# Expert gate and the left half of down as tiles of 4 KB rows, the gate as one job in two PSUM banks

## The chip, the core and the metric

One core of a Trainium2 chip runs the whole program as a single launch. The metric is the device time of that core in microseconds (us). Engines: PE is TensorE (matmuls; PEld its weight loads), DVE is VectorE, ACT is ScalarE, POOL is GpSimd, SP is SyncE, which here only issues loads and stores. Data moves on 16 DMA engines, which all queues share. PSUM has eight banks of 512 float32 columns; `acc` takes four of them (`accs` 0 to 3), `X` the other four.

## What is computed

A decoder trunk of two layers on 256 tokens of width 2048. Layer 0 has attention and a dense SwiGLU, layer 1 attention and an expert SwiGLU (8 experts, 2 for each token, inner width 1024); one RMSNorm ends it. The part that matters here:

```python
def swiglu(h, wg, wu, wd):
    return (jax.nn.silu(h @ wg) * (h @ wu)) @ wd

def moe_swiglu(h, router_w, wg, wu, wd):
    ...
    for e in range(N_EXPERTS):
        y = y + gates[:, e:e + 1] * swiglu(tokens, wg[e], wu[e], wd[e])
    return y.reshape(b, s, d)
```

For each expert `wg` and `wu` are 2048 x 1024 and `wd` is 1024 x 2048, all float32: 8 MB each, 24 MB an expert, read once from HBM.

## The kernel before

**Units and splits.** All weights go through one stream. A *tile* is 1 MB in SBUF (128 partitions x 8 KB); `raw` holds four of them. A tile is two *units* of 128 x 1024 values. Each unit is split into a high and a low part for float32 precision: ACT copies it to `w_hi` (`split_hi`, line 592, the instruction of line 603), DVE subtracts to get `w_lo` (`split_lo`, line 887, instruction of line 893), and PE does three products for each 512 columns (high x high, high x low, low x high), six matmuls a unit in the expert stage (`pass_products`, line 1671, matmuls of lines 1677 to 1679). `w_hi` and `w_lo` have four slots, and ACT waits by `used` until PE is done with the unit four before. Each engine's loop runs over the units; in iteration u ACT and DVE first split unit u + 3 (`LEAD`) and then do whatever else belongs to u, each strictly in this order.

**Loads.** SP issues a tile's load (line 383) as soon as both units of the tile four before have their low parts. A gate or up tile takes 512 rows of the matrix and 512 of its 1024 columns, so a row of the transfer is 2 KB, and a unit holds two chunks of 128 rows for one bank (`load_wide`, line 386). A down tile is 512 rows by 512 of the 2048 columns, 2 KB rows as well.

**A pass** is one expert's 128 token slots, 48 units: gate half 0 (units 0 to 7), up half 0 (8 to 15), gate half 1 (16 to 23), up half 1 (24 to 31), down (32 to 47: columns 0 and 1 interleaved in 32 to 39, then column 2, then 3). Each of the four gate and up jobs fills one bank. After a gate half, silu is made by hand: ACT Exp of the bank (line 846, iteration 7 or 23), DVE's bound of the result (line 1332, the same iteration), ACT Ln (line 851, two iterations later) and Exp (line 855, three later), then on DVE two correcting steps (lines 1337 and 1341, four and five later) and the product with the bank (line 1346, right after). When the up half is done, DVE makes the hidden values (`hid`, line 1353); PE turns them (line 1714, iterations 17 and 33), ACT and DVE split them (lines 858 and 1358). In between DVE makes the slot pick of the next pass (line 1278), and PE the slot products. In the down units ACT copies each finished column block to `y_out` (line 867), POOL stores it to DRAM (line 551), and POOL gathers the tokens of the next pass (line 541), which PE turns (line 1668) and ACT and DVE split (lines 830 and 1300).

**The end.** After the last pass POOL waits for the store of column 2, then issues twelve indirect loads that bring every token's rows back (line 570); DVE adds them, and a last norm multiplies by `final_norm` (line 1384), which SP loads in two halves into `qT` and `kT` (line 437) before the expert passes begin.

The order of the instructions is fixed by the loops; the semaphores `free[0]` and `free[1]` hand the banks back to PE.

## Time and profile before

| | |
|---|---|
| median of 3 runs | 2337.15 us (2335.81 to 2337.19) |
| the profiled execution | 2332.12 us |
| its span | 2330.5 us, mean granted clock 0.985 |
| busy: PE, PEld | 2244.1 us (96%), 1830.2 us (79%) |
| busy: DVE, ACT, POOL | 1563.3 us (67%), 1239.3 us (53%), 383.4 us (16%) |
| moved by DMA | 525.46 MB, mean 225 GB/s over the span |

The profile is of one execution, which lies 5.0 us under the median of the runs. Busy shares are means over stages that differ: the attention and the dense stage fill some three quarters of the span, the expert passes the rest. Matmuls overlap, so that a busy PE is not a PE at its peak; its waits are read better from PEld, whose idle time before an instruction is given with what ended it.

### The profile page before, as it was taken

To read this page: it belongs to the slowest core of one execution; us is meant where nothing else is said; L and a number is where in the kernel's file an instruction comes from. 1 tells how busy PE (TensorE), PEld (TensorE's weight loads), DVE (VectorE), ACT (ScalarE), POOL (GpSimd) and SP (SyncE) were. 2 spreads that over 40 slices of the span, in tenths; PEclk is the share of its full clock that TensorE was granted. 3 is DMA by queue.
4 is the path that set the end of the run, shared out by engine and by line. 5 is a ranking of instruction groups with operands and counts; after the bars stand their busy time and mean duration, and the time that the engine had idled before them with its cause. 6 is when DMAs were issued, how large, how long until landed. Compare 5 with 4: busy or idle time off the path is not lost.

```text
span 2330.5 us, 29151 instructions
## 1 busy us (share of the span) xinstructions
PE 2244.1 (96%) x10281; PEld 1830.2 (79%) x10281; DVE 1563.3 (67%) x1712; ACT 1239.3 (53%) x1529; POOL 383.4 (16%) x209
## 2 busy tenths in 40 slices
PE   7999999999999999999999999999979999999994
PEld 5888788888888888888877888877758777777773
DVE  4466675666655566666554457666769999989996
ACT  4445454454444344444444445444547777777774
POOL 2121212222222222222212121121200000000002
PEclk9999999999999999999999999999979999999997
DMA  6454535555555655555554445444669999999996
GB/s 225 159 169 156 181 127 182 170 174 198 183 195 180 201 192 185 196 195 183 181 180 162 163 146 179 154 172 163 215 236 378 375 373 387 379 378 374 373 383 220
DMA packets 261545, 525.46 MB, mean 225 GB/s; under 512 B 15044, under 2 KB 15144, under 8 KB 259944
## 3 DMA queue, kind: packets, MB, share of 16 engines
q1 hardware_dynamic: 248832, 497.33, 61.3%
q0 software_dynamic: 6256, 27.00, 3.1%
q10 hardware_dynamic: 6392, 0.25, 0.2%
q8 instruction: 43, 0.70, 0.1%
q14 instruction: 22, 0.18, 0.0%
HBM read 511.96 MB, written 15.73 MB: 226 GB/s over the span
## 4 chain that ended last, share of the span: by engine, by line
PE 77%; DVE 7%; DMA 7%; issue 4%; ACT 4%; POOL 1%; ACTq 0%; DVEq 0%; SPq 0%; POOLq 0%
PE acc L1399 20%; PE acc L1401 20%; PE acc L1400 20%; PE acc L1677 3%; PE acc L1679 3%; PE acc L1678 3%; DVE w_lo L893 3%; DMA raw<-in_moe_w_gate 2%; ACT w_hi L603 2%; DMA raw<-in_moe_w_up 2%; DMA raw<-in_moe_w_down 1%; PE X L1507 1%; PE X L1416 1%; PE X L1427 0%; PE X L1525 0%
## 5 line engine op out<-in xcount | busy, mean ns | idle before, releaser
L893 DVE TENSOR_TENSOR w_lo<-raw,w_hi 128x1024 fp32r<-128x1024 f32 x801 | 995.6, 1263 | 534.4 <-ACT w_hi L603 532.7
L603 ACT ACTIVATE w_hi<-raw 128x1024 fp32r<-128x1024 f32 x939 | 977.3, 1057 | 663.7 <-PE acc L1401 554.6
L1399 PE MATMUL acc<-w_hi,a_hi 128*128 128x512 f32 x1600 | 631.6, 395 | 8.6 <-POOL w_lo L510 4.7
L1401 PE MATMUL acc<-w_hi,a_lo 128*128 128x512 f32 x1600 | 625.3, 391 | 0.0
L1400 PE MATMUL acc<-w_lo,a_hi 128*128 128x512 f32 x1600 | 624.5, 390 | 0.0
L510 POOL TENSOR_TENSOR w_lo<-raw,w_hi 128x1024 fp32r<-128x1024 f32 x138 | 336.0, 2435 | 1333.8 <-ACT w_hi L603 1023.3
L1399 PEld LDWEIGHTS acc<-w_hi,a_hi 128*128 128x128 f32 x1600 | 301.7, 189 | 73.0 <-issue 6.8
L1401 PEld LDWEIGHTS acc<-w_hi,a_lo 128*128 128x128 f32 x1600 | 301.1, 188 | 63.9
L1400 PEld LDWEIGHTS acc<-w_lo,a_hi 128*128 128x128 f32 x1600 | 301.6, 188 | 60.3
L1677 PE MATMUL acc<-w_hi,a_hi 128*128 128x512 f32 x768 | 310.7, 405 | 8.9 <-DVE w_lo L893 7.9
L1679 PE MATMUL acc<-w_hi,a_lo 128*128 128x512 f32 x768 | 301.1, 392 | 0.0
L1678 PE MATMUL acc<-w_lo,a_hi 128*128 128x512 f32 x768 | 300.4, 391 | 0.0
L1399 PE MATMUL acc<-w_hi,o_hi 128*128 128x512 f32 x608 | 239.9, 395 | 2.4 <-DVE o_lo L1165 2.4
L1401 PE MATMUL acc<-w_hi,o_lo 128*128 128x512 f32 x608 | 237.6, 391 | 0.0
L1400 PE MATMUL acc<-w_lo,o_hi 128*128 128x512 f32 x608 | 237.3, 390 | 0.0
L1677 PEld LDWEIGHTS acc<-w_hi,a_hi 128*128 128x128 f32 x768 | 144.7, 188 | 55.3 <-DVE w_lo L893 26.2
L1679 PEld LDWEIGHTS acc<-w_hi,a_lo 128*128 128x128 f32 x768 | 144.6, 188 | 32.1
L1678 PEld LDWEIGHTS acc<-w_lo,a_hi 128*128 128x128 f32 x768 | 144.9, 189 | 26.2
L1399 PEld LDWEIGHTS acc<-w_hi,o_hi 128*128 128x128 f32 x608 | 114.6, 188 | 26.8 <-DVE o_lo L1165 2.6
L1401 PEld LDWEIGHTS acc<-w_hi,o_lo 128*128 128x128 f32 x608 | 114.5, 188 | 24.2
L1400 PEld LDWEIGHTS acc<-w_lo,o_hi 128*128 128x128 f32 x608 | 114.6, 188 | 23.1
L541 POOL DMA_INDIRECT scr<-tokens_dram,slot_token x9 | 9.6, 1072 | 420.6 <-DVE slot_token L1294 420.6
(225 smaller groups left out, 1404.7 us busy)
## 6 DMA issues: line engine op xcount, KB each, us to landing
raw<-in_w_in SPq DMA_DIRECT2D x112, 1024.0 KB, 4.9
raw<-in_moe_w_gate SPq DMA_DIRECT2D x64, 1024.0 KB, 7.1
raw<-in_moe_w_up SPq DMA_DIRECT2D x64, 1024.0 KB, 5.7
raw<-in_moe_w_down SPq DMA_DIRECT2D x64, 1024.0 KB, 5.6
raw<-in_dense_w_gate SPq DMA_DIRECT2D x44, 1024.0 KB, 5.0
raw<-in_dense_w_up SPq DMA_DIRECT2D x44, 1024.0 KB, 5.0
raw<-in_dense_w_down SPq DMA_DIRECT2D x44, 1024.0 KB, 5.1
raw<-in_w_out SPq DMA_DIRECT2D x32, 1024.0 KB, 5.1
```

The source lines that it names most:

```text
L510: nc.gpsimd.tensor_tensor(w_lo[:, u % SPLIT_SLOTS], raw[:, (u // TILE_UNITS) % RAW_SLOTS, u % TILE_UNITS], w_hi[:, u % SPLIT_SLOTS].bitcas ...
L541: pool.indirect_dma_start(x_rows[:], None, tokens_dram[:], bass.IndirectOffsetOnAxis(slot_token[:, 0:1], 0))\
L603: nc.scalar.activation(w_hi[:, slot], raw[:, tile % RAW_SLOTS, u % TILE_UNITS], ACT.Copy)\
L893: nc.vector.tensor_tensor(w_lo[:, slot], raw[:, (u // TILE_UNITS) % RAW_SLOTS, u % TILE_UNITS], w_hi[:, slot].bitcast(F32), ALU.subtract). ...
L1399: nc.tensor.matmul(dst, hi, w_hi[:, slot, c], start=first and c == 0, stop=False)
L1400: nc.tensor.matmul(dst, hi, w_lo[:, slot, c], start=False, stop=False)
L1401: ins = nc.tensor.matmul(dst, lo, w_hi[:, slot, c], start=False, stop=last and c == UNIT_CHUNKS - 1)
L1416: ins = nc.tensor.transpose(X[:, bank, at:at + P], h[:, b, col:col + P], ident[:])
L1507: ins = nc.tensor.transpose(X[:, 2 * n + hd // 2, at:at + P], v[:, b, hd * P:(hd + 1) * P], ident[:])
L1677: nc.tensor.matmul(dst, hi, w_hi[:, slot, c], start=first and c == 0, stop=False)
L1678: nc.tensor.matmul(dst, hi, w_lo[:, slot, c], start=False, stop=False)
L1679: ins = nc.tensor.matmul(dst, lo, w_hi[:, slot, c], start=False, stop=last and c == UNIT_CHUNKS - 1)
```

## The change

The gate's tiles become 256 full rows of 4 KB (`load_rows`), each unit 128 rows by all 1024 columns. A gate unit then has one chunk of rows for two banks: `wide_products` fills `accs` 0 and 1 over units 0 to 15. Exp, bound, Ln, Exp, the two steps and the silu product run once on 1024 columns, at units 15, 16, 17, 18, 19, 20 and 20; the scratch of Ln and Exp is `qT`. Up half 0 is units 16 to 23 in bank 2, up half 1 units 24 to 31 in bank 3. Of down, columns 0 and 1 come in four tiles of 4 KB rows (units 32 to 39, both banks at once), then columns 2 and 3 as before. Columns 0 and 1 of y are copied in one instruction at unit 39. `final_norm` is loaded once, whole, into a slot of `raw` behind the last weight tile. SP increments a semaphore before each load of a pass. The parts left out below are the bank waits of the other branches, the hidden values of each half, and the units of the pick.

```diff
-    down_units = [(c, k) for cs in ((0, 1),) for k0 in (0, 2) for c in cs for k in (k0, k0 + 1)]
-    down_units += [(c, k) for c in range(2, NCOL) for k in range(HALVES * DOWN_UNITS)]
-    PASS_UNITS = DOWN0 + len(down_units)
+    UP0, UP1, DOWN23 = CH, CH + UP_UNITS, DOWN0 + F_EXP // P
+    down_units = [(c, k) for c in range(2, NCOL) for k in range(HALVES * DOWN_UNITS)]
+    PASS_UNITS = DOWN23 + len(down_units)
     PASS_TILES = PASS_UNITS // TILE_UNITS
-    down_end = {DOWN0 + n: c for n, (c, k) in enumerate(down_units) if k == HALVES * DOWN_UNITS - 1}
+    assert UP1 + UP_UNITS == DOWN0 and HALVES == 2 and NCOL == 4
+    EXP_AT, BOUND_AT, LN_AT, GUESS_AT, STEP_AT, SILU_AT = UP0 - 1, UP0, UP0 + 1, UP0 + 2, (UP0 + 3, UP0 + 4), UP0 + 4
+    hid_at = {UP1 - 1: 0, DOWN0 - 1: 1}
+    y_at = {DOWN23 - 1: (0, 2), DOWN23 + 3: (2, 3), PASS_UNITS - 1: (3, 4)}
+    pick_made, pick_moved = UP1 + 2, UP1 + 3
     slots_at, slots_read = DOWN0 - 2, DOWN0
-    turn_x_at = {DOWN0 + 8: 0, DOWN0 + 10: 1, DOWN0 + 12: 2, PASS_UNITS - 2: 3}
-    turn_at = {2 * UP_UNITS + 1: 0, DOWN0 + 1: 1}
+    turn_x_at = {DOWN23 + 2 * n: n for n in range(NCOL)}
+    turn_at = {UP1 + 1: 0, DOWN0 + 1: 1}
...
-        silu1, hid1 = nat[:, 2, 0], nat[:, 3, 0]
+        silu1 = nat[:, 2].rearrange("p b n -> p (b n)")
+        hid1 = nat[:, 3]
...
+        FIN_SLOT = 2
+        fin = raw[:, (M0 // TILE_UNITS + FIN_SLOT) % RAW_SLOTS].rearrange("p u c n -> p (u c n)")
...
-                    load_wide(tile, wg[0], slice(0, COLS))
-                    tile += CH // GC
-                    sp_.wait_ge(rows_out, 16 * NCOL)
-                    for half, t in enumerate(fin):
-                        sp_.dma_start(t, final_norm.rearrange("(a n) -> a n", a=1)[:, half * (D // 2):(half + 1) * (D // 2)]
-                                      .broadcast_to([P, D // 2])).then_inc(fin_in, 16)
+                    def load_rows(tile, src, per=0, i=None):
+                        slot = tile % RAW_SLOTS
+                        low_ready(sp_, TILE_UNITS * (tile - RAW_SLOTS) + TILE_UNITS - 1, TILE_UNITS * per, i)
+                        sp_.sem_inc(slot_may, 1)
+                        sp_.dma_start(raw[:, slot].rearrange("p u c n -> p u (c n)"),
+                                      src.rearrange("(u p) n -> p u n", p=P)).then_inc(loaded[slot], 16)
+                    ROWS = TILE_UNITS * P
+                    AHEAD = CH // TILE_UNITS // 2
+                    for t in range(AHEAD):
+                        load_rows(tile + t, wg[0][t * ROWS:(t + 1) * ROWS, :])
+                    tile += AHEAD
                     sp_.wait_ge(table_ready, 1)
...
                     def after_gate(e, i):
                         t = tile
+                        for r in range(AHEAD, 2 * AHEAD):
+                            load_rows(t, wg[e][r * ROWS:(r + 1) * ROWS, :], PASS_TILES, i)
+                            t += 1
                         for half in range(HALVES):
-                            col = slice(half * COLS, (half + 1) * COLS)
-                            if half:
-                                load_wide(t, wg[e], col, PASS_TILES, i)
-                                t += CH // GC
-                            load_wide(t, wu[e], col, PASS_TILES, i)
+                            load_wide(t, wu[e], slice(half * COLS, (half + 1) * COLS), PASS_TILES, i)
                             t += CH // GC
+                        for r in range(F_EXP // ROWS):
+                            load_rows(t, wd[e][r * ROWS:(r + 1) * ROWS, 0:2 * COLS], PASS_TILES, i)
+                            t += 1
                         for n, (c, k) in enumerate(down_units):
...
+                    low_ready(sp_, TILE_UNITS * (t + FIN_SLOT - RAW_SLOTS) + TILE_UNITS - 1, PASS_UNITS, passes - 1)
+                    sp_.dma_start(fin, final_norm.rearrange("(a n) -> a n", a=1).broadcast_to([P, D])).then_inc(fin_in, 16)
...
                 for u in range(PASS_UNITS):
                     split_hi(M0 + u + LEAD, PASS_UNITS, i)
-                    if u < DOWN0 and u % (2 * UP_UNITS) == UP_UNITS - 1:
-                        half = u // (2 * UP_UNITS)
+                    if u == EXP_AT:
                         act.wait_ge(used, lin(M0 + u + 1, PASS_UNITS, i))
                         act.wait_ge(slot_ready, i + 1)
-                        act.wait_ge(free[0], lin(ffn_uses[1] - 2 + 3 * half, 4, i))
-                        nc.scalar.activation(eg[:, 0], accs[:, 2 * half], ACT.Exp, scale=slot_nrr).then_inc(g_exp, 1)
-                    if u < DOWN0 and u % (2 * UP_UNITS) == UP_UNITS + 1:
-                        half = u // (2 * UP_UNITS)
-                        act.wait_ge(e_bounded, lin(half + 1, HALVES, i))
-                        nc.scalar.activation(eg[:, 1], eg[:, 0], ACT.Ln, bias=1.0).then_inc(e_ln, 1)
-                    if u < DOWN0 and u % (2 * UP_UNITS) == UP_UNITS + 2:
-                        half = u // (2 * UP_UNITS)
-                        act.wait_ge(e_ln, lin(half + 1, HALVES, i))
-                        nc.scalar.activation(eg[:, 1], eg[:, 1], ACT.Exp, scale=-1.0).then_inc(guess_ready, 1)
+                        act.wait_ge(free[0], lin(ffn_uses[1] - 1, 2, i))
+                        nc.scalar.activation(e_all, accs[:, 0:2].rearrange("p a n -> p (a n)"), ACT.Exp, scale=slot_nrr)\
+                          .then_inc(g_exp, 1)
+                    if u == LN_AT:
+                        act.wait_ge(e_bounded, i + 1)
+                        nc.scalar.activation(guess, e_all, ACT.Ln, bias=1.0).then_inc(e_ln, 1)
+                    if u == GUESS_AT:
+                        act.wait_ge(e_ln, i + 1)
+                        nc.scalar.activation(guess, guess, ACT.Exp, scale=-1.0).then_inc(guess_ready, 1)
...
-                    if u in down_end:
-                        c = down_end[u]
+                    if u in y_at:
+                        c, end = y_at[u]
                         act.wait_ge(used, lin(M0 + u + 1, PASS_UNITS, i))
                         if c == 0:
                             act.wait_ge(rows_out, lin(16 * NCOL, 48, i))
-                        nc.scalar.activation(y_out[:, c * COLS:(c + 1) * COLS], accs[:, c], ACT.Copy)\
-                          .then_inc(free[c % 2], 1)
+                        nc.scalar.activation(y_out[:, c * COLS:end * COLS], accs[:, c:end].rearrange("p a n -> p (a n)"),
+                                             ACT.Copy).then_inc(free[c // 2], 1)
...
                 for u in range(PASS_UNITS):
                     split_lo(M0 + u + LEAD, PASS_UNITS, i)
-                    half, step = u // (2 * UP_UNITS), u % (2 * UP_UNITS) - (UP_UNITS - 1)
-                    if u < DOWN0 and step == 0:
-                        dve.wait_ge(g_exp, lin(gexp[1] + 2 + half + 1, HALVES, i))
-                        nc.vector.tensor_scalar(eg[:, 0], eg[:, 0], E_MAX, None, ALU.min).then_inc(e_bounded, 1)
...
+                    if u == BOUND_AT:
+                        dve.wait_ge(g_exp, lin(gexp[1] + 2 + 1, 1, i))
+                        nc.vector.tensor_scalar(e_all, e_all, E_MAX, None, ALU.min).then_inc(e_bounded, 1)
+                    if u == STEP_AT[0]:
+                        dve.wait_ge(guess_ready, i + 1)
+                        nc.vector.scalar_tensor_tensor(out=e_all, in0=e_all, scalar=1.0, in1=guess,
+                                                       op0=ALU.add, op1=ALU.mult).then_inc(dve_own, 1)
                         own.up()
-                    if u < DOWN0 and step == 5:
+                    if u == STEP_AT[1]:
                         dve.wait_ge(dve_own, own.now())
-                        nc.vector.tensor_tensor(silu1, accs[:, 2 * half], eg[:, 0], ALU.mult).then_inc(free[0], 1)
-                    if u < DOWN0 and u % (2 * UP_UNITS) == 2 * UP_UNITS - 1:
-                        half = u // (2 * UP_UNITS)
+                        nc.vector.scalar_tensor_tensor(out=e_all, in0=e_all, scalar=2.0, in1=guess,
+                                                       op0=ALU.subtract, op1=ALU.mult).then_inc(dve_own, 1)
+                        own.up()
+                    if u == SILU_AT:
+                        dve.wait_ge(dve_own, own.now())
+                        dve.wait_ge(free[1], lin(ffn_uses[1] - 2, 4, i))
+                        nc.vector.tensor_tensor(silu1, accs[:, 0:2].rearrange("p a n -> p (a n)"), e_all, ALU.mult)\
+                          .then_inc(free[0], 1)
...
+            def wide_products(lhs_hi, lhs_lo, k, last, u, i):
...
+                for c in range(2):
+                    hi, lo, dst = lhs_hi[:, k], lhs_lo[:, k], accs[:, c]
+                    nc.tensor.matmul(dst, hi, w_hi[:, slot, c], start=k == 0, stop=False)
+                    nc.tensor.matmul(dst, hi, w_lo[:, slot, c], start=False, stop=False)
+                    ins = nc.tensor.matmul(dst, lo, w_hi[:, slot, c], start=False, stop=last)
+                ins.then_inc(used, 1)
...
             with pe.Fori(0, passes) as i:
                 for u in range(PASS_UNITS):
...
+                    if u < UP0:
+                        if u == 0:
+                            pe.wait_ge(free[0], lin(ffn_uses[1], 2, i))
+                        if u % GC == 0:
+                            pe.wait_ge(turned_lo, lin(u // GC + 1, 4, i))
+                        wide_products(x_hi, x_lo, u, u == CH - 1, u, i)
...
+                    elif u < DOWN23:
+                        k = u - DOWN0
+                        if k == 0:
+                            pe.wait_ge(free[0], lin(ffn_uses[1] + 1, 2, i))
+                        if k % GC == 0:
+                            pe.wait_ge(hT_ready, lin(GROUPS[0] + k // GC + 1, HALVES, i))
+                        wide_products(hT_h, hT_l, k, k == F_EXP // P - 1, u, i)
...
```

## Rows read from the trace of the kernel before

**Rows 1.** The page: DMA busy tenths by slice, and the gate's load issues.
```profile
DMA  6454535555555655555554445444669999999996
...
raw<-in_moe_w_gate SPq DMA_DIRECT2D x64, 1024.0 KB, 7.1
```

**Rows 2.** Stretches: PE, PEld, DVE, ACT, POOL busy; clock, DMA share, GB/s.
```profile
700.00:800.00 100.00, 100.00 (x452) 82.94 (x450) 56.11 (x44) 41.33 (x41) 22.03 (x10) 1.00 0.57 191
1850.00:2250.00 400.00, 392.42 (x1767) 311.66 (x1767) 364.92 (x389) 314.50 (x355) 15.26 (x23) 1.00 1.03 379
```

**Rows 3.** Chain of waits, 1700 to 2331: start, us, what.
```profile
1811.72 0.70 DVE eg L1341
...
2245.13 0.69 DVE eg L1341
```

**Rows 4.** Waits of one pass, 2103 to 2175.3: us in total, times, longest.
```profile
PEld acc L1677 <- DVE w_lo L893: 3.8, 8, 1.2
ACT w_hi L603 <- DMA raw<-in_moe_w_gate: 3.8, 6, 0.9
```

**Rows 5.** Timeline, PEld, 2098 to 2176: start, us; in brackets idle before, releaser.
```profile
2106.18 0.42 PEld L1714 LDWEIGHTS X<-ident,nat 128*128 128x128 f32 x4 [0.34 <-DVE nat L1353]
...
2150.83 0.19 PEld L1677 LDWEIGHTS acc<-w_hi,a_hi 128*128 128x128 f32 x1 [0.22 <-DVE w_lo L893]
...
2167.04 0.19 PEld L1677 LDWEIGHTS acc<-w_hi,a_hi 128*128 128x128 f32 x1 [0.28 <-DVE w_lo L893]
2171.17 0.19 PEld L1677 LDWEIGHTS acc<-w_hi,a_hi 128*128 128x128 f32 x1 [0.17 <-DVE w_lo L893]
2172.91 0.19 PEld L1677 LDWEIGHTS acc<-w_hi,a_hi 128*128 128x128 f32 x1 [0.51 <-DVE w_lo L893]
2175.36 0.19 PEld L1677 LDWEIGHTS acc<-w_hi,a_hi 128*128 128x128 f32 x1 [1.23 <-DVE w_lo L893]
```

**Rows 6.** Groups by line and shape, 1850 to 2250: busy us, mean ns of one.
```profile
L893 DVE TENSOR_TENSOR w_lo<-raw,w_hi 128x1024 fp32r<-128x1024 f32 x265 | 314.8, 1221 | 34.5 <-ACT w_hi L603 33.8
L603 ACT ACTIVATE w_hi<-raw 128x1024 fp32r<-128x1024 f32 x266 | 273.4, 1055 | 70.5 <-PE acc L1679 27.1 <-DMA raw<-in_moe_w_gate 19.9 <-DMA raw<-in_moe_w_up 11.8
L1346 DVE TENSOR_TENSOR nat<-acc,eg 128x512 f32<-128x512 f32 x11 | 7.6, 692 | 0.4
L858 ACT ACTIVATE a_hi<-X 128x512 fp32r<-128x512 f32 x10 | 6.0, 600 | 8.0 <-PE X L1714 8.0
L1332 DVE TENSOR_SCALAR eg<-eg 128x512 f32<-128x512 f32 x11 | 4.6, 422 | 0.0
L1278 DVE TENSOR_SCALAR wT<-sp,rt 128x128 f32<-128x128 f32 x20 | 4.4, 282 | 0.0
```

**Rows 7.** Timeline around the exp of gate half 1, 2113 to 2128.
```profile
2113.52 0.39 PE L1677 MATMUL acc<-w_hi,a_hi 128*128 128x512 f32 x1
2114.88 0.39 PE L1677 MATMUL acc<-w_hi,a_hi 128*128 128x512 f32 x1
2115.16 0.69 ACT L846 ACTIVATE eg<-acc,rt 128x512 f32<-128x512 f32 x1 [0.38 <-PE acc L1679]
2124.92 3.48 DVE L893 TENSOR_TENSOR w_lo<-raw,w_hi 128x1024 fp32r<-128x1024 f32 x3
```

**Rows 8.** Stretches, columns as Rows 2: x in, first weights in, output out.
```profile
4.00:6.50 2.50, 0.00 (x0) 0.00 (x0) 0.00 (x0) 0.00 (x0) 1.95 (x5) 1.00 1.02 423
13.00:20.00 7.00, 4.86 (x20) 4.07 (x19) 7.00 (x13) 6.31 (x14) 0.00 (x0) 1.00 1.05 394
2324.70:2329.20 4.50, 0.00 (x0) 0.00 (x0) 2.39 (x2) 0.00 (x0) 0.00 (x0) 0.50 1.01 407
```

**Rows 9.** Timeline of the end, 2262 to 2331, DVE and POOL.
```profile
2287.92 2.36 DVE L893 TENSOR_TENSOR w_lo<-raw,w_hi 128x1024 fp32r<-128x1024 f32 x2 [1.24 <-ACT w_hi L603]
2292.51 0.55 POOL L551 DMA_DIRECT2D slots_dram<-nat  x1 [7.36 <-ACT nat L867]
2295.64 2.04 POOL L570 DMA_INDIRECT o_hi<-slots_dram,home  x1 [2.58 <-DMA slots_dram<-nat]
```

More of the change, by code:

```diff
@@ L463, in _ @@
                         e = sp_.value_load(table[0:1, bass.ds(i + 1, 1)], min_val=0, max_val=EXPERTS - 1)
-                        load_wide(t, wg[e], slice(0, COLS), PASS_TILES, i)
+                        for r in range(AHEAD):
+                            load_rows(t + r, wg[e][r * ROWS:(r + 1) * ROWS, :], PASS_TILES, i)
                     t = after_gate(e, passes - 1)
@@ L542, in gather_rows, with y_done @@
                     .then_inc(gathered, 16)
-            def y_done(jobs_, i):
-                for s in range(2):
-                    pool.wait_ge(free[s], lin(ffn_uses[1] + jobs_[s], 4, i))
+            def y_done(s, per, count, i):
+                pool.wait_ge(free[s], lin(ffn_uses[1] + count, per, i))
                 pool.sem_inc(transfer_may, 1)
@@ L1384, in _ @@
                     nc.vector.scalar_tensor_tensor(out=h[:, b, half], in0=h[:, b, half], scalar=rr[:, b:b + 1],
-                                                   in1=fin[half.start // (D // 2)], op0=ALU.mult, op1=ALU.mult).then_inc(r_ready, 1)
+                                                   in1=fin[:, half], op0=ALU.mult, op1=ALU.mult).then_inc(r_ready, 1)
         @block.tensor
```

66 lines of the change are left out of this document (30 added, 36 removed).

## The prediction

> **What bounds the kernel now.** I read the page's slices first: from slice 30 on the DMA engines are at 9 tenths [rows 1], in every earlier one lower on average. The table of stretches puts numbers on it: in the dense stage DMA is busy 0.57 of the time and the tensor engine all of it; in the expert stage DMA is at 1.03, with VectorE at 0.91 and ScalarE at 0.79 [rows 2]. The change touches the expert stage alone. The chain of waits repeats itself there: the VectorE instruction of line 1341 for half 0 recurs at 1811.72 and, six passes on, at 2245.13 [rows 3], so a pass takes 433.41 / 6 = 72.2 us. There are 8 passes: 64 gate loads of 1 MB [rows 1], 8 to an expert's gate.
>
> What does TensorE need of these 72.2 us? A unit of six matmuls begins at 2113.52 and the next at 2114.88 [rows 7]: 1.36 us, 48 units 65.3 us, the rest transposes. Its waits for `w_lo` in one pass are 3.8 us [rows 4], so 68.4 us are work. The list of these waits in order of time [rows 5] shows two kinds. Five small ones from 2150.83 to 2167.04 (0.22, 0.26, 0.51, 0.66, 0.28: 1.93 us) lie where ScalarE waits for the loads [rows 4]: **starvation**, from the last units of down to the first of the gate, after the gather and while the y stores share the engines. Three more (0.17, 0.51, 1.23: 1.91 us) follow at once where VectorE puts three silu instructions between its splits: **the silu burst** of gate half 0. Half 1's burst, with the same instructions at 2120 to 2125, costs nothing: after the turn at 2106 no wait stands in the list until 2150. So the stage has three limits within five per cent of each other: the queue (379 GB/s x 72.2 us [rows 2] are 27.4 MB, and those at 394 GB/s [rows 8] 69.5 us), TensorE 68.4, and VectorE 0.91 x 72.2 = 65.9.
>
> **The change, part by part.**
>
> *Longer rows.* 12 of the 24 tiles of a pass (8 gate, 4 down) come as 4 KB rows. No weight load of before has them. Loads of 2 KB rows at a full queue run at 394 GB/s, the load of x in 8 KB rows at 423; the nearest row by size is the store of the output in 4 KB rows, 407 [rows 8]. Time per row on one of 16 engines: 2048 x 16 / 394 = 83.2 ns, and 309.9 ns for 8 KB; the straight line between gives 158.8 ns for 4 KB, an estimate of 413 GB/s. A tile of 1.0486 MB then takes 2.54 us in place of 2.66: 0.12 us each, 0.96 on the gate's 8, 1.45 on all 12. Bounds: nothing (394), and 0.18 us a tile (423).
> It pays only where the queue is late. The starved stretch ends inside the gate, so I count the gate's 8 tiles: starvation falls from 1.93 to 0.97 us. Its own bounds are no change and 1.93 regained.
>
> *One wide gate job.* The gate fills two banks over units 0 to 15; exp, bound, Ln, exp and the silu steps then run once on 1024 columns. The busy time falls: VectorE's instructions go from 0.69 us for 512 columns to the 1.22 of the split's 1024 [rows 6], so three save 3 x (2 x 0.69 - 1.22) = 0.5 us a pass. But the order of issue decides. I follow it from the start of the gate's exp (T = 0), for TensorE running undisturbed as at 2115.16 [rows 7]. There the next unit began at 2114.88, T - 0.28; so TensorE wants unit 16 + n at -0.28 + 1.36 n.
> ScalarE: exp of 1024 columns is 0.69 plus the step from 0.60 to 1.06 that the copies show [rows 6, 7], about 1.15; back to back I take 0.1 off each for the fixed 0.14 that those two copies leave, an estimate. So exp to 1.15, split 19 to 2.1, split 20 to 3.05. Then Ln waits for the bound.
> VectorE: split 19's low part from 2.13 to 3.35, then the bound (0.42 for 512, 0.28 for 128 [rows 6], hence 0.61 for 1024) to 3.95. So Ln starts at 4.0, 1.0 us after ScalarE is ready for it; queued behind Ln on ScalarE are split 21 (to 6.0), the second exp (7.0), split 22 (7.9) and split 23 (8.9). In the kernel before the bound stood an iteration earlier and was half as long, and ScalarE never waited for it.
> VectorE again: low part 20 to 5.1, 21 from 6.06 to 7.3, 22 from 7.97 to 9.2; from there it is never idle, 1.13 us for each split in a row (three take 3.48 [rows 7]): step 1 to 10.3, low 23 to 11.45, step 2 to 12.6, silu to 13.85, low 24 to 15.0.
> TensorE wants unit 24 at -0.28 + 8 x 1.36 = 10.6. It gets it at 15.0: **4.4 us lost**, spread as 0.8, 0.6, 0.9 and 2.1 over units 21 to 24. In half 1 of before the same low part (32, eight units on) is the first of the three at 2124.92 and ends near 2126.1, T + 10.9 [rows 7], against a demand at 10.6 plus the slot products between: no loss, as observed. The lower bound leaves ScalarE's delay out: from 2.13 VectorE alone needs 6 splits x 1.13, bound, two steps and silu, 11 us, hence 13.1 and 2.5 us lost. Upper bound: 4.4 plus the 0.5 that an empty lead would add at entry. I take 4.4, the row-by-row sum; 1.91 of the burst of before goes.
> After that VectorE gains 0.2 us a unit and has hid, the turn, pick and slots to do by unit 33, as before; low part 30 comes about when it is wanted. I count no further loss, at most 0.5 us.
>
> *Without a price.* The products keep their number; two banks by turns is what the dense stage does with its two blocks, at 452 matmul records in 100 us [rows 2]. y 0 and 1 are copied in one instruction at unit 39; their banks are wanted again at the next unit 0, 8 units on. The up banks wait for y 2 and 3 of the pass before, 16 units old. The hidden half 0 is turned at unit 25 rather than 17 and used at 32. The added semaphore step on SP comes once per load, every 3 us.
>
> *The final gain.* It leaves SP's queue ahead of the pass count, where SP then waited for the table anyway: nothing is gained. It now goes out as one 1 MB load when unit 45 is split, 2290.28 by the VectorE row, while the chain of the end runs through the y 2 store issued at 2292.51 and the twelve indirect returns behind it from 2295.64 [rows 9]. 1 MB at 423 GB/s is 2.5 us of queue. Bounds: 0 (done before the store moves) and 2.5; I take 1.
> The Trainium skill ("DMA: Bandwidth & Descriptors", section "Queues, rings and completion order") says that an engine goes round between its queues packet by packet; by that a 2 KB row of the store would wait behind an 8 KB one of the gain each time, and the price would be the whole 2.5, the forecast 1.5 us more.
>
> *Sum.* Per pass -0.96 - 1.91 + 4.4 = +1.53 us; 8 passes 12.2, the end 1: +13.2 us. Against the profiled execution's 2332.12 us this is 2345.3; the median of the runs shown lies 5.0 above it, so I forecast 2337.15 + 13.2 = **2350.4 us**.
>
> **The rivals.**
> (A) *The queue paces the pass, faster.* One mechanism: the loads are the last to arrive all through, and TensorE's loss in the gate falls into time in which it would have waited for data. For it: DMA at 1.03 and ScalarE's waits for loads [rows 2, 4]. Against it: between 2106 and 2150 TensorE does not wait once [rows 5], so the queue is not late there. Price: 12 x 0.12 = 1.45 us a pass, 11.6 in all: 2325.6. It decides if the wide burst costs TensorE no more than the 1.9 us of the old one.
> The Trainium skill ("DMA: Bandwidth & Descriptors", section "Why small descriptors are slow (HBM only)") gives each packet about three cycles beside one per 32 bytes. By that a 2 KB row costs 67 for 64 and a 4 KB row 131 for 128, 2.3% less per byte, half of what the rows give; this rival would then come to 6 us, 2331, still faster.
> (B) *A draw.* ScalarE is not held up (the bound comes in time), the burst costs VectorE's own 2.5 us, and starvation falls to 0.97: -0.96 - 1.91 + 2.5 = -0.37 a pass, -3 with all, +1 at the end: 2335. Against it stands the order of issue.
> (C) *Longer rows don't load faster* (the change does not do what it says): the queue is bound elsewhere, 394 GB/s stays. Then -1.91 + 4.4 = +2.5 a pass, 20 in all, 1 to 2.5 at the end: 2358 to 2360. For it: the output store's 407 is only 3% above.
>
> **How the numbers follow.** Forecast 0.56, A 0.20, B 0.15, C 0.09. What this kernel's measurement can tell from no change is about 0.2%, 4.7 us, so slower (above 2341.8) is forecast and C, 0.65; same is B, 0.15; faster is A, 0.20. The low end adds the kindest bounds, burst 2.5 and starvation gone: 2.5 - 1.91 - 1.93 = -1.34 a pass, 2326.4, which is where A lies too; the high end is C with its end at 2.5 and some of the 0.5 us a pass behind the burst: 2362. Both signs hold most of the chance, so the likeliest case's own range: 2342 to 2357.
>
> **What would show it.** Right: in the pass TensorE waits some 4 us for `w_lo` at units 21 to 24, one block of waits where there were two; Ln on ScalarE preceded by about 1 us of idle time that VectorE's bound ends; fewer waits for gate loads; DMA below 1.03 with GB/s down; a period near 73.8 us. The rate of longer rows shows in a stretch of gate loads alone: 413 by my estimate. The y 2 store lands later than 2.3 us after its issue if the gain is in its way. Wrong: a period under 72, or the wide burst passing without waits of TensorE.

## The result, and the profile after

The kernel after takes 2356.86 us (median of 4 runs, 2354.9 to 2360.66), before 2336.48 (4 runs, 2334.99 to 2337.19) on the same chip: ratio 1.0092, interval 1.0076 to 1.0108, so 20.4 us slower. The forecast was 2350.4, 13.2 slower, in a range of 2342 to 2357. The profiled execution of after took 2354.9 us (span 2353.4), 22.8 more than that of before.

The page of after, the lines that answer to [rows 1]:

```profile
DMA  7454545555555565555545445454579999999996
...
raw<-in_moe_w_gate SPq DMA_DIRECT2D x64, 1024.0 KB, 7.5
```

In tenths the expert stage is as full of DMA as before. Two stretches of after, columns as in [rows 2]; the second is ten microseconds in which nearly all that moves is loads with 4 KB rows (0.26 of 4.14 MB are a y store):

```profile
1850.00:2250.00 400.00, 383.35 (x1719) 308.15 (x1718) 354.48 (x357) 303.62 (x324) 15.71 (x23) 0.99 0.97 366
1870.00:1880.00 10.00, 10.00 (x46) 8.29 (x45) 8.40 (x8) 7.13 (x9) 0.28 (x1) 1.00 1.03 414
```

The longer rows load as estimated: 414 GB/s against 394 [rows 8] (413 forecast); the same place in three other passes gives 413 to 414. And yet less was moved per microsecond than before, 366 against 379 GB/s [rows 2]: the queue stood still more. VectorE's 354.48 us busy against 364.92 before are no relief, since 400 us hold 5.3 passes here and 5.5 there: over seven whole passes it is busy 464.88 us here and 463.21 before. No engine got noticeably more to do. The chain of waits names the pass by VectorE's first step (start, us, what):

```profile
1749.38 1.22 DVE eg L1352
...
2274.45 1.22 DVE eg L1352
```

Seven passes in 525.07 us, 75.0 us each, where before took 72.2 [rows 3]. One pass in the timeline of PEld, 2116 to 2134; idle time before, and its releaser, in brackets:

```profile
2120.83 0.19 PEld L1707 LDWEIGHTS acc<-w_hi,a_hi 128*128 128x128 f32 x1 [0.31 <-DVE w_lo L912]
...
2123.00 0.19 PEld L1707 LDWEIGHTS acc<-w_hi,a_hi 128*128 128x128 f32 x1 [0.93 <-DVE w_lo L912]
...
2124.89 0.19 PEld L1707 LDWEIGHTS acc<-w_hi,a_hi 128*128 128x128 f32 x1 [0.65 <-DVE w_lo L912]
...
2127.16 0.19 PEld L1707 LDWEIGHTS acc<-w_hi,a_hi 128*128 128x128 f32 x1 [1.05 <-DVE w_lo L912]
...
2130.78 0.19 PEld L1707 LDWEIGHTS acc<-w_hi,a_hi 128*128 128x128 f32 x1 [2.40 <-DVE w_lo L912]
...
2133.72 0.42 PEld L1751 LDWEIGHTS X<-ident,nat 128*128 128x128 f32 x4 [0.34 <-DVE nat L1371]
```

Where before had the silu burst's three waits of 1.91 us [rows 5] stand five, 5.34 us together, and between the turn of the hidden half (line 1751) and the burst of the next pass, at 2194, one wait of 0.2 us: the starvation of [rows 5] is gone from this pass. ScalarE in the same pass:

```profile
2115.74 1.10 ACT L867 ACTIVATE eg<-acc,rt 128x1024 f32<-128x1024 f32 x1
...
2119.68 1.06 ACT L871 ACTIVATE qT<-eg 128x1024 f32<-128x1024 f32 x1 [0.95 <-DVE eg L1349]
```

Ln (line 871) waits 0.95 us for the bound, as worked out (1.0). So far all is as forecast. What was not forecast shows in stretches of 4.6 us that begin with the low part that ended the long wait, in two passes:

```profile
1905.30:1909.90 4.60, 4.41 (x21) 3.48 (x22) 4.60 (x6) 1.85 (x3) 0.00 (x0) 1.00 0.66 216
1979.40:1984.00 4.60, 4.49 (x13) 3.48 (x14) 4.60 (x6) 1.06 (x1) 0.00 (x0) 0.63 0.67 220
1981.00:1983.00 2.00, 2.00 (x6) 1.53 (x5) 2.00 (x3) 1.06 (x1) 0.00 (x0) 0.50 0.46 86
```

In the first pass the granted clock (third column from the end) is 1.00 behind the burst, in the second 0.63. The third line, 2 us inside the second stretch, has 0.50, the lower of the clock's two levels, 1.2 GHz. Such a stretch stands behind the burst in 5 of the 8 passes. The four whole passes that have one (ScalarE's exp of line 867 to the next) take 75.4 to 75.9 us, mean 75.6; of the three that have none the first of the stage takes 74.6 and the two from 1890.44 and 2115.74 take 74.0, mean 74.2.

### The profile page after: what moved, and what is told of

It is laid out like the page before. It is cut to its first block, busy times and chain, and to the rows that moved or that the text cites. A ratio compares the mean times of both kernels' runs of the same rounds, so it can differ in the third digit from the quotient of the medians.

```text
span 2353.4 us, 29254 instructions
## 1 busy us (share of the span) xinstructions
PE 2250.9 (96%) x10281; PEld 1837.2 (78%) x10281; DVE 1565.2 (67%) x1680; ACT 1236.9 (53%) x1497; POOL 383.4 (16%) x209
## 3 DMA queue, kind: packets, MB, share of 16 engines
q1 hardware_dynamic: 224112, 497.33, 61.3%
## 4 chain that ended last, share of the span: by engine, by line
PE 86%; DVE 6%; ACT 3%; issue 3%; DMA 1%; POOL 1%; DVEq 0%; ACTq 0%; POOLq 0%; SPq 0%
PE acc L1418 20%; PE acc L1420 20%; PE acc L1419 20%; PE acc L1696 4%; PE acc L1698 4%; PE acc L1697 4%; PE acc L1707 3%; PE acc L1708 3%; PE acc L1709 3%; DVE w_lo L912 2%; ACT w_hi L625 1%; PE X L1687 1%; PE X L1526 1%; PE X L1435 1%; PE X L1446 0%
## 5 line engine op out<-in xcount | busy, mean ns | idle before, releaser
L1418 PEld LDWEIGHTS acc<-w_hi,a_hi 128*128 128x128 f32 x1600 | 301.5, 188 | 71.5 <-issue 5.4
L1420 PEld LDWEIGHTS acc<-w_hi,a_lo 128*128 128x128 f32 x1600 | 301.1, 188 | 63.7
L1419 PEld LDWEIGHTS acc<-w_lo,a_hi 128*128 128x128 f32 x1600 | 301.6, 189 | 60.3
L1707 PEld LDWEIGHTS acc<-w_hi,a_hi 128*128 128x128 f32 x384 | 73.9, 192 | 57.2 <-DVE w_lo L912 44.5
```

The source lines that it names most:

```text
L1418: nc.tensor.matmul(dst, hi, w_hi[:, slot, c], start=first and c == 0, stop=False)
L1419: nc.tensor.matmul(dst, hi, w_lo[:, slot, c], start=False, stop=False)
L1420: ins = nc.tensor.matmul(dst, lo, w_hi[:, slot, c], start=False, stop=last and c == UNIT_CHUNKS - 1)
L1707: nc.tensor.matmul(dst, hi, w_hi[:, slot, c], start=first and c == 0, stop=False)
```

## Experiments

Theory 1: the order of VectorE's queue makes the waits (low parts stand behind the bound, the two steps and silu of the one 1024-column job), and the clock falls because TensorE has stood waiting. Theory 2: the new transfers set the pass and VectorE's queue only shows it. A rival on the clock alone: it falls by its own schedule. In the table, the pass is the mean distance of the gate's first exp over seven passes of the profiled execution; the waits are the sum of the view of TensorE's waits over 1740 to 2270 us; "clock" counts the passes, of eight, with a stretch under 0.95 behind the burst. Differences between kernels in the text are of medians or of ratios, which agree within 2 us.

| kernel | median us | ratio to before, interval | pass us | waits us | clock |
|---|---|---|---|---|---|
| before | 2335.3 to 2336.8 | 1 | 72.2 | 30.2 | 0 |
| after | 2356.86 | 1.0092 (1.0076 to 1.0108) | 75.0 | 41.0 | 5 |
| e1 bound early | 2351.87 | 1.0073 (1.0055 to 1.0092) | 74.1 | 35.5 | 5 |
| e2 steps spread | 2349.56 | 1.0059 (1.0042 to 1.0076) | 73.9 | 43.6 | 0 |
| e3 filler | 2349.87 | 1.0060 (1.0043 to 1.0077) | 74.4 | 32.3 | 0 |
| e4 two halves | 2342.17 | 1.0025 (1.0011 to 1.0039) | 72.7 | 36.8 | 0 |
| e5 2 KB rows | 2368.21 | 1.0143 (1.0116 to 1.0170) | 76.7 | 57.5 | 4 |
| e6 GpSimd | 2386.03 | 1.0210 (1.0189 to 1.0231) | 78.0 | 62.4 | 5 |
| e7 halves, GpSimd | 2358.38 | 1.0089 (1.0067 to 1.0111) | 74.7 | 49.7 | 0 |
| e8 e7, 2 KB rows | 2364.51 | 1.0115 (1.0095 to 1.0135) | 76.1 | 61.3 | 0 |
| e9 halves, pick, gain | 2335.42 | 0.9995 (0.9982 to 1.0008) | 72.9 | 37.7 | 0 |
| e10 down alone | 2341.12 | 1.0016 (1.0004 to 1.0028) | 72.6 | 33.9 | 0 |
| e11 e10, pick | 2339.56 | 1.0019 (1.0008 to 1.0029) | 72.6 | 31.5 | 0 |
| e12 e9, early gather | 2323.90 | 0.9948 (0.9934 to 0.9962) | 71.7 | 25.1 | 0 |

**e1, the bound an iteration earlier.**
```diff
-... = UP0 - 1, UP0, UP0 + 1, UP0 + 2, (UP0 + 3, UP0 + 4), UP0 + 4
+... = UP0 - 1, UP0 - 1, UP0 + 1, UP0 + 2, (UP0 + 3, UP0 + 4), UP0 + 4   # EXP, BOUND, LN, ...
```


> After the change TensorE waits five times in a pass for DVE's low parts, 0.31, 0.93, 0.65, 1.05 and 2.40 us (5.34 in all), where DVE handles the 1,024-column bound, steps and silu job. Here the bound is handled one iteration earlier, in that of the exp, ahead of the low part of unit 19. Theory 1 (the order of DVE's queue makes the waits): Ln no longer waits 0.95 us, the first four waits shrink to about 1.1 us together and the last, of about 2.2 us, stays; a pass loses 3.3 us in place of 5.3, so 2 us x 8 = 16 us at most less, and where Ln's gain is eaten again by the copies behind it 9: 2341 to 2348 us. TensorE's granted clock, which falls behind the 2.40 us wait in 5 of 8 passes, still falls in some, as that wait stays. Theory 2 (the transfers of the new tiles set the pass, and DVE's queue only shows it): nothing that DVE does earlier helps, 2355 to 2358 us, and the waits come back elsewhere in the pass.

4 to 5 us came back (1.0092 to 1.0073), less than theory 1's 9, more than theory 2's none; 2351.87 lies between the two ranges, and its interval overlaps that of after, so that the shorter waits are plainer than the gain. Timeline of PEld in one pass of e1:

```profile
2040.49 0.19 PEld L1707 LDWEIGHTS acc<-w_hi,a_hi 128*128 128x128 f32 x1 [0.15 <-DVE w_lo L912]
...
2043.33 0.19 PEld L1707 LDWEIGHTS acc<-w_hi,a_hi 128*128 128x128 f32 x1 [0.26 <-DVE w_lo L912]
...
2045.23 0.19 PEld L1707 LDWEIGHTS acc<-w_hi,a_hi 128*128 128x128 f32 x1 [0.68 <-DVE w_lo L912]
...
2047.50 0.19 PEld L1707 LDWEIGHTS acc<-w_hi,a_hi 128*128 128x128 f32 x1 [1.05 <-DVE w_lo L912]
...
2051.12 0.19 PEld L1707 LDWEIGHTS acc<-w_hi,a_hi 128*128 128x128 f32 x1 [2.40 <-DVE w_lo L912]
```

The first waits shrank, 2.94 to 2.1 us (1.1 expected), and the last stayed at 2.40 to the hundredth: the low part that ends it stands behind the second step and silu, which this edit does not move. Part of the gain went into more small waits in the gate (0.26, 0.17 and 0.38 us from 1869 on; 2.0 us in all over seven passes, 0.9 after), which fits a queue that is late again when the burst costs less. The clock falls in five passes, as after: the four whole ones take 74.6 to 75.1 us, the three others 72.9 to 73.8.

**e2, the second step and silu spread.**
```diff
-... (UP0 + 3, UP0 + 4), UP0 + 4
+... (UP0 + 3, UP0 + 5), UP0 + 6   # STEP_AT, SILU_AT
```


> The same instructions as after the change, but the second step and the silu job are handled one and two iterations later (second step with the low part of unit 23's iteration, silu with unit 24's), so that DVE makes a low part between each two 1,024-column instructions. Theory 1 (the order of DVE's queue): the five waits become some seven of under 1 us, about 3.9 us in place of 5.34, or 1.4 us a pass and 11 us; and as no wait of 2.4 us is left, TensorE's granted clock stays at 1.00 in the stretch behind the burst in all 8 passes, which is worth the 1.5 us by which 5 of the 8 passes of after are longer (75.4 to 75.9 against 74.0), another 7 us: about 2340 us (2336 to 2348). Rival on the clock (it falls by its own schedule, whatever TensorE waited): the clock still falls in about 5 passes, 2346 us. Theory 2 (transfers set the pass): 2355 to 2358.

7.3 us faster than after, 1.6 above the range of theory 1, and not through the waits, where I expected 1.4 us a pass. One pass of e2, PEld:

```profile
2041.89 0.19 PEld L1707 LDWEIGHTS acc<-w_hi,a_hi 128*128 128x128 f32 x1 [0.94 <-DVE w_lo L912]
...
2043.78 0.19 PEld L1707 LDWEIGHTS acc<-w_hi,a_hi 128*128 128x128 f32 x1 [0.66 <-DVE w_lo L912]
...
2046.05 0.19 PEld L1707 LDWEIGHTS acc<-w_hi,a_hi 128*128 128x128 f32 x1 [1.04 <-DVE w_lo L912]
...
2049.46 0.19 PEld L1707 LDWEIGHTS acc<-w_hi,a_hi 128*128 128x128 f32 x1 [0.81 <-DVE w_lo L912]
...
2052.39 0.42 PEld L1751 LDWEIGHTS X<-ident,nat 128*128 128x128 f32 x4 [1.70 <-DVE nat L1371]
```

The 2.40 us wait is now 0.81, and the transposes of the hidden half (line 1751), which need silu, wait 1.70 in place of 0.34. Over 530 us TensorE waits even longer than after, 43.6 against 41.0 us; yet no pass shows a fallen clock and all take 73.8 to 74.1 us. So what the longer passes of after have above the others is the clock's, and it is the long single wait that brings it, not the sum of the waits. The other runs agree: the clock falls in 4 or 5 passes of every kernel with waits of 2.4 us (after, e1, e5, e6), and in none of e7 and e8, which wait 49.7 and 61.3 us in pieces of at most 1.3.

**e3, a filler in the long wait.**
```diff
+    FILL = 16
...
+                    if u == UP1 - 1:
+                        for n in range(FILL):
+                            nc.tensor.transpose(X[:, 1, P:2 * P], ident[:], ident[:])
```


> After the change with 16 more 128x128 transposes of the identity on TensorE in each pass, queued ahead of the matmuls of unit 23 or 24, where TensorE waits 2.40 us for the low part; their output is thrown away into a free part of a PSUM bank. They do no work of the computation. Theory 1 (the clock falls because TensorE stood still): the wait is the same for the rest, but TensorE is busy for 1 to 2 us of it, the granted clock stays at 1.00 behind the burst in all or nearly all passes, and the 5 longer passes come down from 75.4 to 75.9 us to 74.0: about 2349 us (2346 to 2352). Rival (the clock falls for another reason, such as the load of the whole pass): the clock still falls in about 5 passes, and the transposes cost nothing or up to 1 us a pass: 2356 to 2365 us.

2349.87, as theory 1 has it (2349). The pass at 1980 in e3, TensorE's filler and then the stretch behind it, the columns as above:

```profile
1978.73 1.91 PE L1748 MATMUL X<-ident 128*128 128x128 f32 x16
...
1980.80:1985.40 4.60, 4.54 (x21) 3.61 (x22) 4.60 (x6) 1.98 (x3) 0.00 (x0) 1.00 0.57 204
```

The low part comes no earlier, but TensorE works 1.9 us of the 2.4 on transposes that nobody reads, and the granted clock stays at 1.00 in every pass. The last four whole passes of e3 take 74.0 to 74.3 us, the first three 74.5 to 75.0 with the clock up as well. The rival on the clock is out.

**e4, the gate's job in two halves again.** Bank 0 from unit 15, bank 1 from unit 23; rows, banks and products stay.
```diff
-    EXP_AT, BOUND_AT, LN_AT, GUESS_AT, STEP_AT, SILU_AT = UP0 - 1, UP0, UP0 + 1, ...
+    EXP_AT, BOUND_AT, LN_AT, GUESS_AT, STEP1_AT, STEP2_AT = (
+        {UP0 - 1 + n: 0, UP1 - 1 + n: 1} for n in (0, 0, 2, 3, 4, 5))
```


> One part of the change undone: the gate stays in two PSUM banks with 4 KB rows, but its exp, bound, Ln, steps and silu are again two jobs of 512 columns each, the first over the units where before had it at the turn to up's left half, the second from unit 23 on. So DVE never handles more than one 512-column pair of steps between two low parts. Theory 1 (the width of the one job makes the burst): the 5.34 us of waits go back to about the 1.9 us that before had at its silu bursts, the clock stays at 1.00, the starvation by the queue stays away as 4 KB rows stay: a pass of 70 to 72 us, 2318 to 2334 us with the 2 us of the end still lost; below before if the rows' gain shows. Theory 2 (the transfers of the new tiles set the pass): 2350 to 2358. Theory 3 (4 KB rows are worth nothing in time): equal to before but for the end, 2336 to 2340.

14.7 us of the 20.4 come back, the clock's share among them: the one job is most of the loss, and theory 2 (2350 to 2358) is out. But 2342 is 8 us above the range of theory 1. The view of TensorE's waits, 1740 to 2270, by line (us in total, times, longest):

```profile
PEld acc L1710 <- DVE w_lo L914: 14.2, 34, 1.3
PEld acc L1721 <- DVE w_lo L914: 13.8, 24, 1.3
PEld X L1765 <- DVE nat L1385: 7.1, 14, 0.7
PEld X L1701 <- DMA scr<-tokens_dram,slot_token: 1.7, 3, 1.2
```

The waits of lines 1721 and 1765, some 3 us a pass, are two half jobs 8 units apart (16 before) with the pick between them: VectorE idles 0.5 us in all from 1892 to 1931 there, and TensorE waits out what the low parts' lead does not cover. So the closer order seems to take back what the 4 KB rows save. Of the 5 to 6 us above before 2 are the end's; the rest is about what the wide left half of down costs by itself (e10), but no run separates it.

**e5, only the rows undone.**
```diff
-  sp_.dma_start(raw[:, slot]...(u (c n)), src...).then_inc(loaded[slot], 16)
+  for c in range(UNIT_CHUNKS):
+      sp_.dma_start(raw[:, slot, :, c], src[:, c * COLS:(c + 1) * COLS]...).then_inc((loaded, loaded2)[c][slot], 16)
```


> After the change with only the rows undone: each of the 16 gate and left-down tiles of a pass is moved by two DMAs of 512 KB with 2 KB rows in place of one of 1 MB with 4 KB rows; buffers, jobs and all orders stay. At 394 against 413 GB/s a tile takes 0.12 us longer, 1.9 us a pass of queue time. Theory 1 (in this kernel DVE's burst sets the pass and the queue has slack, since TensorE never waited for a tile outside the burst): most of the 1.9 us is hidden, waits of 0.2 to 0.6 us for tiles come back in the gate, 2356 to 2362 us. Rival (the queue paces every pass, and the 4 KB rows are what held the loss to 20 us): all of it shows, 15 us more, 2370 to 2374 us. If the rows are worth nothing on the chip: 2356 to 2358, with no new waits.

11.9 us (1.0143 against 1.0092), 1.5 us a pass. The expectation counts 16 tiles; they are 12, and 12 x 0.12 = 1.44 us: nearly all of it shows, so neither range holds (2356 to 2362, 2370 to 2374). That each tile is now two transfers is no price of its own: ten microseconds of such loads (1875 to 1885) move 393 GB/s, as one transfer a tile did in [rows 8]. The loss shows as starvation in the gate (line 1703; 0.9 us in after) and as longer waits at the burst (line 1714; 39.1 in after), where waits of 0.3 to 0.7 and 0.5 us now stand ahead of the four long ones (0.3 to 0.4 in most passes of after):

```profile
PEld acc L1714 <- DVE w_lo L919: 46.1, 52, 2.4
PEld acc L1703 <- DVE w_lo L919: 8.5, 25, 0.7
```

The queue is late at the gate even in a kernel that leaves it idle elsewhere; it seems that four tiles of buffer do not carry a lead from the burst over to the next gate.

**e6, GpSimd makes four low parts a pass.**
```diff
+    POOL_AT = (19, 23, 27, 31)
...
-            return u < M0 and u % 4 == POOL_UNIT
+            return u % 4 == POOL_UNIT if u < M0 else (u - M0) % PASS_UNITS in POOL_AT
...
```


> After the change, with the low parts of units 19, 23, 27 and 31 of each pass made by GpSimd, which stands idle there, in place of DVE; the 2.4 us that GpSimd takes for one, and a DVE low part stretched from 1.2 to 1.8 us beside it, are seen in the earlier stages. Nothing else is changed. Theory 1 (DVE's queue makes the burst): DVE sheds 4 x 1.14 = 4.6 us a pass, of which up to 4 x 0.6 may be lost again to stretched neighbours; the 5.3 us of waits in the burst fall to 1 to 3, no wait stays near 2.4 us, the granted clock stays at 1.00 in nearly all passes; 3 to 4.5 us a pass less, 2322 to 2335 us. Theory 2 (the transfers set the pass) or a GpSimd that slows DVE by as much as it relieves it: 2350 to 2358.

29 us slower than after, outside all ranges. The two steps (lines 1362 and 1367) in one pass, VectorE, and GpSimd's low parts, the first of them beside the steps:

```profile
1990.80 1.22 DVE L1362 SCALAR_TENSOR_TENSOR eg<-eg,qT 128x1024 f32<-128x1024 f32 x1
1992.05 3.29 DVE L1367 SCALAR_TENSOR_TENSOR eg<-eg,qT 128x1024 f32<-128x1024 f32 x1
```

```profile
1990.96 3.30 POOL L539 TENSOR_TENSOR w_lo<-raw,w_hi 128x1024 fp32r<-128x1024 f32 x1 [3.53 <-DVE w_lo L922]
...
2007.38 4.46 POOL L539 TENSOR_TENSOR w_lo<-raw,w_hi 128x1024 fp32r<-128x1024 f32 x1 [4.81 <-DVE w_lo L922]
```

The second step takes 3.29 us, in every pass (1.22 in after); GpSimd's low parts take 3.30 and 4.46 (2.4 alone, and 2.4 for the other two of most passes). The waits move to GpSimd's low parts, 33.3 us of the 62.4. This says nothing against theory 1; the helper was too slow for a unit of 1.36 us, and slowed its neighbour. The Trainium skill ("SBUF — State Buffer", section "SBUF: two separate sides") says that a VectorE instruction with two SBUF inputs and a GpSimd one that reads SBUF exclude each other for a whole instruction. The rows agree: the low part ends at 1994.26 and the step at 1995.34, 1.08 us later, about its own time alone.

**e7 and e8, halves with GpSimd, with 4 KB and 2 KB rows** (with the pick and gain of e9).


> A version meant to beat both: 4 KB rows and the two-bank gate stay; the gate's exp to silu runs in two halves of 512 columns as in the run before with that edit (72.7 us a pass); GpSimd makes the low parts of units 19, 23, 27 and 31; the pick of the next slots moves from units 26 and 27 to units 8 and 9; the final norm's gain is loaded behind the last store of the pass and not beside it. Theory 1: TensorE's waits at the two jobs (3.5 us a pass) fall to under 1, what is left is the queue, 68.5 to 70.5 us a pass; the store before the return takes 2.3 us again and not 4.3: 2305 to 2325 us, below before. If the queue already paced the halves (its waits of 0.2 to 0.4 us in the gate only grow): 2330 to 2338.

> The run beside it (halves, four low parts on GpSimd, the pick earlier, the late gain) with 2 KB rows again, each 4 KB tile as two DMAs of 512 KB: what the 4 KB rows alone are worth once DVE's queue is out of the way. Theory 1 (then the queue paces the pass): 16 x 0.12 = 1.9 us a pass, 10 to 16 us more than the run beside it. If TensorE paces the pass instead, 0 to 5 us more. If the rows are worth nothing: the same within 2 us.

GpSimd spoils this too: 2358.38, above both ranges, and 23 us above e9, which leaves only GpSimd's low parts out. The rows alone are worth 6.1 us here (1.0115 against 1.0089), between the two ranges of e8, whose 16 tiles are again 12.

**e9, halves, the pick earlier, the gain later.**
```diff
-    pick_made, pick_moved = UP1 + 2, UP1 + 3
+    pick_made, pick_moved = 8, 9
-  sp_.dma_start(fin, final_norm...)      # with the spare loads
+  sp_.dma_start(fin, final_norm...)      # behind SP's last y store
```


> The run with the gate's jobs in two halves (2342 us) and two more edits, without GpSimd's low parts: the pick of the next slots (0.87 and 0.17 us of DVE) is made at units 8 and 9, where DVE waits for tiles, and not at units 26 and 27 between the two jobs; and the final norm's gain is loaded behind the last y store of SP's queue. Theory 1 (between units 15 and 34 DVE itself is the bound, so each us taken out of that stretch comes off the pass): 1.0 us a pass, 8 us, and 2 us at the end, as the store before the return then lands in 2.3 us and not 4.3: 2330 to 2336 us. If the pick was hidden behind other waits: only the end's 2 us, 2339 to 2341. If it delays the gate's low parts as much as it frees the later ones: the same.

6.8 us off e4, level with before, and in the range of theory 1 at its upper end. In its profile the y 2 store lands 2.31 us after its issue again; that is 2 of the 6.8, and some 5 are left for the pick, where 8 were expected. What is left differs between passes; PEld at the end of one, 1998 to 2010:

```profile
2002.47 0.42 PEld L1701 LDWEIGHTS X<-ident,scr 128*128 128x128 f32 x4 [1.36 <-DMA scr<-tokens_dram,slot_token]
...
2005.25 0.19 PEld L1721 LDWEIGHTS acc<-w_hi,a_hi 128*128 128x128 f32 x1 [1.16 <-DVE w_lo L914]
...
2008.83 0.19 PEld L1721 LDWEIGHTS acc<-w_hi,a_hi 128*128 128x128 f32 x1 [0.51 <-DVE w_lo L914]
```

TensorE waits 1.36 us for the gathered token rows at unit 40 and 1.67 for the low parts behind. The five passes with a wait for these rows take 71.7 to 76.4 us, mean 73.3, the two without 71.5 and 72.2 (the expectation of e12 gives these groups a little otherwise).

**e10, down's left half alone in 4 KB rows** on the kernel before, **and e11**, with the pick moved as well.
```diff
+    for r in range(F_EXP // ROWS):
+        load_rows(t, wd[e][r * ROWS:(r + 1) * ROWS, 0:2 * COLS], PASS_TILES, i)
+        t += 1
+    ... wide_products(hT_h, hT_l, k, k == F_EXP // P - 1, u, i)
```


> The kernel before with one part of the change alone: the 4 tiles of down's left half come as 4 KB rows and are multiplied into two banks unit by unit; gate, jobs, orders and the final gain's load stay as before. Theory 1 (4 KB rows are worth 0.12 us a tile wherever the queue is late; the loss of the change comes from the gate's one job alone): 0.3 to 0.5 us a pass, 2332 to 2336 us, with shorter waits for tiles in the gate that follows. Rival (the gain comes only with the gate's 8 tiles, as the waits lie there): no change, 2336 to 2338. If the wide down itself costs (two 512-column copies of y fall in one iteration): up to 0.6 us a pass more, 2338 to 2342.

> The run beside it (down's left half alone in 4 KB rows), with the pick of the next slots at units 8 and 9 in place of 20 and 21. In the kernel before, no wait of TensorE follows the pick there, since the second job of the gate comes only 3 us later and DVE is not late: 0 us, the same as the run beside it within 2 us. If DVE's lead over TensorE is what that stretch lives on: up to 1 us a pass, 2324 to 2330. If the pick at unit 8 delays low parts that are already late behind their tiles: up to 0.9 us a pass slower, 2338 to 2342.

No gain but a loss, 1.0016 and 1.0019, small and clear of 1: e10 lies in the range for a wide down that itself costs (2338 to 2342), and e11 comes out as e10, as expected first. The waits for low parts did not shrink, 29.2 us against 26.1 in the same stretch of before. Two of e10's passes have a pair of waits behind the gathered token rows of a size that no pass of before has there; the sum by line, and the pair in the first of the two:

```profile
PEld acc L1687 <- DVE w_lo L903: 29.2, 53, 1.3
...
1855.35 0.19 PEld L1687 LDWEIGHTS acc<-w_hi,a_hi 128*128 128x128 f32 x1 [1.15 <-DVE w_lo L903]
...
1859.00 0.19 PEld L1687 LDWEIGHTS acc<-w_hi,a_hi 128*128 128x128 f32 x1 [0.51 <-DVE w_lo L903]
```

The starvation before the gate is as it was; the 4 tiles of down lie ahead of the gather and the y stores behind which it begins. This part of the change brings no gain and by itself costs 4 to 5 us; whether through the two copies of y in one iteration or through the gather that follows was not taken apart. In after, where the burst leaves the loads ahead, no such pair stands. It comes back in e9.

**e12, e9 with the gather 8 units earlier.**
```diff
-    slots_at, slots_read = DOWN0 - 2, DOWN0
+    slots_at, token_read, slots_read = UP1 - 4, UP1, DOWN0
+  read_token: ... nc.vector.tensor_copy(slot_token[:], X[:, 1, 0:1]).then_inc(token_ready, 1)
-  pool.wait_ge(slot_ready, lin(n + 1, per, i))     # gather_rows
+  pool.wait_ge(token_ready, lin(n + 1, per, i))
```


> The run that came level with before (jobs in two halves, pick at units 8 and 9, late gain), with the gather of the next pass's token rows sent 8 units earlier: the slots' matmuls go from unit 30 to unit 20, and VectorE reads the token numbers at unit 24 and only the gate values at unit 32. In that run the gather leaves at unit 32, and in some passes TensorE waits 0.5 to 1.4 us for its rows at unit 40 and 1 to 1.7 us more for low parts right behind; such passes take 72.4 to 76.4 us, the others 71.0 to 71.7. Theory 1 (between units 20 and 32 DVE is the bound and the queue has slack, so the gather is free there): no wait for gathered rows is left, all passes near 71 to 71.7: 2322 to 2330 us. Rival (the queue is full all through, and the 1 MB of the gather only changes its place): the waits for tiles grow by as much elsewhere, 2332 to 2338 us.

2323.9 us, 0.9948 of before: this version beats both kernels, 33 us below after. (Its profiled execution was the longest of its five, 2331.21; its passes take 70.4 to 73.0 us, not all near 71.) Its waits, 1740 to 2270, and the end on GpSimd's queue:

```profile
PEld acc L1719 <- DVE w_lo L915: 12.9, 15, 1.9
PEld X L1774 <- DVE nat L1392: 8.5, 15, 1.8
PEld acc L1730 <- DVE w_lo L915: 2.7, 5, 0.9
```

```profile
2292.16 0.55 POOL L574 DMA_DIRECT2D slots_dram<-nat  x1 [5.38 <-ACT nat L889]
2295.29 0.98 POOL L593 DMA_INDIRECT o_hi<-slots_dram,home  x1 [2.59 <-DMA slots_dram<-nat]
```

No wait for gathered rows is left, the sum is 25.1 us against 37.7 in e9, and the store lands as in [rows 9]. The 1 MB of the gather now travels where VectorE is the bound and the queue has room: from unit 20 on, VectorE was busy 19.83 of twenty microseconds of e9 (2044 to 2064), in which 348 GB/s moved, and 371 in the next twenty; in e12 (2037.5 to 2057.5) they moved 358 and then 383.

## Why the prediction was right, and what it missed

The sign and the mechanism were right, and the measured 2356.86 lies inside the range by 0.1 us; that it does is in part luck, as the terms show.

- *The rate of longer rows*: 413 GB/s forecast, 414 measured; rival C is out. The Trainium skill's rule on packets ("DMA: Bandwidth & Descriptors", section "Why small descriptors are slow (HBM only)") gave 2.3%; the rows give 5%, and they decide.
- *Starvation*: forecast 1.93 to 0.97 us a pass, measured gone but for 0.9 us in seven passes. By e4 and e5 it takes both, the rows and the burst; that the queue fills its buffers while the burst holds TensorE up is my reading. In e4, with the rows but without the burst's long waits, 0.2 to 0.4 us stand before several gate units again, and in e5, with the burst but 2 KB rows, 8.5 us in seven passes. e5 shows the rows' worth in this kernel, 1.5 us a pass, the 12 x 0.12 of rival A.
- *The one wide job*: forecast 0.8, 0.6, 0.9 and 2.1 us, 4.4 in all; measured 0.93, 0.65, 1.05 and 2.40, with 0.31 ahead (the 0.5 that the upper bound kept for an empty lead): 5.34. e4 shows that it is the cause: 14.7 of 20.4 us go with it. The 0.5 us a pass of busy time that the wide instructions were to save does not show: VectorE is busy as long over seven passes as before.
- *A pass by these terms*: -1.93 - 1.91 + 5.34 = +1.50, forecast +1.53. That these agree is luck: the starvation gave back 0.97 more than forecast, and the burst cost 0.94 more. The passes without a fallen clock are at 74.0 to 74.6, 1.8 to 2.4 above before's 72.2, so 0.3 us of a pass or more is left without a term.
- **The term that was missing**: the sum took every unit at 1.36 us, and "without a price" let the products pass. In 5 of 8 passes the units behind the 2.40 us wait run at 1.2 GHz: 75.6 against 74.0 to 74.6 us, 7 to 8 us in five passes. e3 takes this alone away and gains 7.0 us; e2, which leaves the sum of the waits as it is, gains 7.3. It is what carries the result from the forecast to the edge of the range.
- *The end*: 1 us forecast within 0 to 2.5, measured 2.0. The y 2 store on GpSimd's queue, and the first return behind it:

```profile
2313.84 0.55 POOL L573 DMA_DIRECT2D slots_dram<-nat  x1 [5.36 <-ACT nat L886]
2319.00 0.98 POOL L592 DMA_INDIRECT o_hi<-slots_dram,home  x1 [4.62 <-DMA slots_dram<-nat]
```

The return waits 4.62 us, 2.58 in [rows 9]. The gain's load had left SP at 2312.28. In e9, where the gain goes out behind the last store, the y 2 store lands in 2.31 us again. The measured 2.0 is above the 1 that I took. The Trainium skill ("DMA: Bandwidth & Descriptors", section "Queues, rings and completion order") has the turns by packet from which the prediction got 2.5; the delay is near that, though the section counts several descriptors to a packet, so that turns row by row were the prediction's own reading, and no run here shows how the turns are cut.
- *The sum again*: 8 x 1.5 + 7 to 8 + 2 = 21 to 22, against 22.8 us between the profiled executions. Rivals A and B fell because the burst cost what the order of issue said. The rows' worth that rival A counted is real, though: 12 us in e5, 6 between e7 and e8, none in e10.

## What to carry to other kernels

Widening a job can cost, though its instructions are shorter in sum, if the engine that runs it also feeds the bottleneck in order: follow its queue instruction by instruction against the feeding deadline, as rows allow it. Price a new long wait of TensorE twice, once for itself and once for the clock behind it. And when an engine, not the queue, is the bound in a stretch, send there the transfers that are late elsewhere: the early gather was worth 11 us, as much as the longer rows.
